# One matmul of 512 columns for the high weights in the feed-forward of block 2

**Profile.** How to read it: one execution, slowest core, us unless ns; L and a number is a source line. 1 busy time by engine, 2 the same in 40 slices (tenths; PEclk the granted TensorE clock), 3 DMA queues, 4 the chain that set the end, 5 groups by cost and what they waited for, 6 DMA issues and landing times. The chain is left out here.

```text
span 4287.8 us, 45097 instructions
## 1 busy us (share of the span) xinstructions
PE 3500.5 (82%) x15340; PEld 2255.3 (53%) x15340; DVE 2414.4 (56%) x5200; ACT 1344.6 (31%) x2779; POOL 1596.4 (37%) x1680
## 2 busy tenths in 40 slices
PE   7988878888887777777777677777789989999899
PEld 3855633233223223222576422222259979999699
DVE  3365646566556656554365655666445565655555
ACT  3264311112111111111365211111144554445553
POOL 0010456666666666666010466666610020000200
PEclk9999989999998898899888899998989999999999
DMA  5222489999999999999121799999944524545144
GB/s 195 98 81 99 145 315 394 403 411 393 392 407 365 359 366 354 355 352 363 59 99 69 287 357 365 354 369 354 358 184 170 188 78 159 184 159 186 70 169 156
DMA packets 246386, 1095.98 MB, mean 256 GB/s; under 512 B 27281, under 2 KB 30609, under 8 KB 227345
## 3 DMA queue, kind: packets, MB, share of 16 engines
q0 software_dynamic: 221184, 805.40, 48.9%
q1 hardware_dynamic: 24976, 287.73, 18.1%
HBM read 1091.97 MB, written 1.05 MB: 255 GB/s over the span
## 5 line engine op out<-in xcount | busy, mean ns | idle before, releaser
L1907 PE MATMUL ps<-v_rows,diagonal 128*128 128x512 f32 x3072 | 1577.6, 665 | 533.8 <-issue 199.9
L1787 DVE CUSTOM_DVE_ANT_0 u_rows<-u_rows,ps 128x1024 f32<-128x1024 f32 x768 | 931.9, 1221 | 843.5 <-DMA u_rows<-in_u,experts 673.6
L1907 PEld LDWEIGHTS ps<-v_rows,diagonal 128*128 128x128 f32 x3072 | 619.9, 211 | 1466.1 <-issue 1212.5
L1759 POOL DMA_INDIRECT v_rows<-in_v,experts x768 | 728.0, 948 | 559.1 <-issue 213.8
L1749 POOL DMA_INDIRECT u_rows<-in_u,experts x768 | 734.2, 956 | 349.8 <-issue 219.8
L1838 ACT ACTIVATE hidden<-hidden 128x2 f32<-128x2 f32 x384 | 77.8, 203 | 1829.5 <-DVEq L1789 922.3
L2989 DVE TENSOR_TENSOR weights_low<-ring,weights_high 128x1024 fp32r<-128x1024 f32 (+2 forms) x344 | 396.9, 1162 | 381.0 <-ACT weights_high L2982 379.9
L2620 PE MATMUL ps<-h_high,weights_high 128*128 128x256 f32 x1664 | 486.3, 292 | 17.4 <-DVE h_low L2497 15.3
L2620 PE MATMUL ps<-h_low,weights_high 128*128 128x256 f32 x1664 | 473.9, 285 | 0.0
L2620 PE MATMUL ps<-h_high,weights_low 128*128 128x256 f32 x1664 | 473.5, 285 | 0.0
L2982 ACT ACTIVATE weights_high<-ring 128x1024 fp32r<-128x1024 f32 (+2 forms) x344 | 337.3, 989 | 146.2 <-PE ps L2620 82.5
(11 more groups left out here) (364 smaller groups left out, 4356.1 us busy)
## 6 DMA issues: line engine op xcount, KB each, us to landing
ring<-in_ffn_gu SPq DMA_DIRECT2D x44, 2048.0 KB
ring<-in_w_in SPq DMA_DIRECT2D x26, 2048.0 KB
ring<-in_w_mod SPq DMA_DIRECT2D x24, 2048.0 KB
ring<-in_ffn_down SPq DMA_DIRECT2D x32, 1408.0 KB
ring<-in_peer_wq SPq DMA_DIRECT2D x8, 2048.0 KB
u_rows<-in_u,experts POOLq DMA_INDIRECT x768
v_rows<-in_v,experts POOLq DMA_INDIRECT x768
ring<-in_w_out SPq DMA_DIRECT2D x4, 2048.0 KB
```

The lines of the kernel that those rows point to most:

```text
L1759: pool.indirect_dma_start(self.VROWS[n % V_SLOTS][:, :], None, m.dram["v"], bass.IndirectOffsetOnAxis(ap=self.IDX[:, n:n + 1], axis=0)).th ...
L1787: dve.tensor_tensor_reduce(rows[:, :], rows[:, :], self.rows(), 1.0, 0.0, ALU.mult, ALU.add, self.HID[:, t % 2, s + r:s + r + 1])
L1907: mm = pe.matmul(self.A.ps[:, self.Y_BANK + half, :], self.DIAG[:, (g % DIAGONALS) * GROUP + r, :], rows[:, half * 512:(half + 1) * 512], ...
```

**Timings so far.**

- time, median of 3 runs: 4289.4 us (4287.87 to 4293.3)
- the profiled execution: 4289.55 us, span 4287.8 us
- busy of the span: PE, PEld, DVE, ACT, POOL: 3500.5, 2255.3, 2414.4, 1344.6, 1596.4 us
- matmuls of block 2's pieces started in 3590 to 3615 us: 210, granted clock 1.00, PE busy 25.00 us
- PE idle before block 2's matmuls: h_low 30.0 us (27 times), hidden_low 15.9 us (8), gated 6.4 us (24)
- part (L2748) and the add behind its drain (L2750): start at 3705.69 and 3706.18 us; 0.42 and 0.43 us long

**Task.**

```python
D_MODEL, SEQ, D_FF = 1024, 256, 2816

def swiglu_ffn(h, w_gate, w_up, w_down):
    return (jax.nn.silu(h @ w_gate) * (h @ w_up)) @ w_down

for l in range(DEPTH):            # DEPTH = 2
    x = x + 0.5 * swiglu_ffn(rms_norm_2(x, ffn1_norm[l]), ffn1_w_gate[l], ffn1_w_up[l], ffn1_w_down[l])
    ...                           # retention and latent attention
    x = x + 0.5 * swiglu_ffn(rms_norm_2(x, ffn2_norm[l]), ffn2_w_gate[l], ffn2_w_up[l], ffn2_w_down[l])
```

**Change tried.** In the gate-up and down jobs the high weights meet the high and the low half of the operand in one matmul of 512 columns that fills the whole bank; the two halves lie side by side in one tile for that. The low weights meet the high half in a matmul of 256 columns into the first half of the bank. VectorE adds the two halves of the bank with a reduction when it reads it, followed by a drain and by the operation that read the bank before.

```diff
 class Halves:
-    def __init__(self, m, high, low, source, gain=None):
-        self.m, self.high, self.low, self.source, self.gain = m, high, low, source, gain
+    def __init__(self, m, both, source, gain=None):
+        self.m, self.both, self.source, self.gain = m, both, source, gain
+        self.high, self.low = both[:, :, 0, :], both[:, :, 1, :]
...
+class Wide:
+    def whole(self, q):
+        return self.A.ps[:, self.bank(q), :].rearrange("p (s t) -> p t s", s=2)
+
+    def multiply(self, pe, q, h, l):
+        m, ks, both = self.m, self.chunks(q), self.operand.both
+        out = self.A.ps[:, self.bank(q), :]
+        if self.opens(q):
+            pe.wait_ge(m.psum_free.sem, self.products + self.output(q) + 1)
+        pe.wait_ge(m.split_low.sem, self.flow.low + self.first + q + 1)
+        for i, k in enumerate(ks):
+            if self.output(q) == 0:
+                self.operand.ready(pe, k)
+            pe.matmul(out, h[:, i, :], both[:, k, :, :].rearrange("p s t -> p (s t)"), start=(self.opens(q) and i == 0), stop=False)
+            mm = pe.matmul(out[:, 0:T], l[:, i, :], both[:, k, 0, :], start=False, stop=(self.ends(q) and k == ks[-1]))
+        mm.then_inc(m.piece_done.sem, 1)
...
-class GateUp(Rooted):
+class GateUp(Wide, Rooted):
...
-            dve.tensor_tensor(self.gated(i), self.psum(q), self.S.rstd, ALU.mult).then_inc(m.psum_free.sem, 1)
+            dve.tensor_reduce(self.gated(i), self.whole(q), AX_X, ALU.add)
+            dve.drain()
+            dve.tensor_tensor(self.gated(i), self.gated(i), self.S.rstd, ALU.mult).then_inc(m.psum_free.sem, 1)
             if i:
                 self.rest(dve, i - 1)
         else:
+            up = self.S.part[:, i % 2, :]
+            dve.tensor_reduce(up, self.whole(q), AX_X, ALU.add)
+            dve.drain()
             dve.wait_ge(m.silu_done.sem, self.silus + i + 1)
-            dve.tensor_tensor(self.gated(i), self.psum(q), self.gated(i), ALU.mult).then_inc(m.psum_free.sem, 1)
+            dve.tensor_tensor(self.gated(i), up, self.gated(i), ALU.mult).then_inc(m.psum_free.sem, 1)
...
-class Down(Job):
+class Down(Wide, Job):
...
-            dve.scalar_tensor_tensor(part, self.psum(q), 0.5, self.S.rstd, ALU.mult, ALU.mult)
+            dve.tensor_reduce(part, self.whole(q), AX_X, ALU.add)
+            dve.drain()
+            dve.scalar_tensor_tensor(part, part, 0.5, self.S.rstd, ALU.mult, ALU.mult)
...
-            self.hid = [m.sb(ffn, f"hidden_{part}", [P, KF, T], F32R) for part in ("high", "low")]
+            self.hid = m.sb(ffn, "hidden", [P, KF, 2, T], F32R)
...
-        self.halves = [m.sb(ctx, f"h_{part}", [P, KD, T], F32R) for part in ("high", "low")]
+        self.halves = m.sb(ctx, "h_halves", [P, KD, 2, T], F32R)
```

More of the change, by code:

```diff
@@ L2667, in __init__ @@
         m.hid_low.passed(KF)
-        self.high, self.low = S.hid
+        self.both = S.hid[:, :, :, :]
+        self.high, self.low = self.both[:, :, 0, :], self.both[:, :, 1, :]
     def columns(self, q):
@@ L3154, in behind @@
     def behind(layer, at):
-        return Behind(m, A, S, Halves(m, *S.halves, x, lambda k: par(layer, at, k)))
+        return Behind(m, A, S, Halves(m, S.halves[:, :, :, :], x, lambda k: par(layer, at, k)))
     def ffn(stats, following):
```

**After the run.** The kernel now needs 3.2% more time.

The changed kernel takes 4436.71 us (median of 9 runs, 4423.46 to 4446.94), the kernel before 4296.98 us over its 10 runs: a ratio of 1.0317, 95% interval 1.0296 to 1.0337. It is slower by about 140 us, and the forecast was 4415 us.

A forecast was written before the change was run, and what follows sets the result against it. The gate-up loop of split, subtraction, bank read and silu was taken to set the pace, not TensorE. Reductions +132 us, down products about 9 us back, longer ends +3 us: +126 us, 4415 us, range 4385 to 4450.

The forecast's parts named there:

- the ring, not TensorE, ended the gate-up jobs although TensorE looked full: Gate-up pieces: split, subtraction, bank read and silu wait on each other, 3.00 us a piece against TensorE's 2.86 us.
- The 210 matmuls in 25 us: Gate-up, TensorE's pace: taken as 0.119 us per matmul, so 24 matmuls or 2.86 us per piece.
- The 15.9 us of waiting for hidden_low: Start of the down product: TensorE's wait of 15.9 us, read as showing that the loop already ends last.
- the reduction costs 0.75 us for each of 176 pieces, 132 us: Gate-up loop: reduction 0.68 us plus drain 0.07 us lengthen each piece to 3.75 us; 4 stages x 44 pieces, +132 us.
- the wide matmul gives TensorE 14 ns for each of 2,112 groups, 30 us: TensorE: three matmuls of 0.36 us become two of about 0.35 us, some 14 ns per triple, 30 us in all.
- the down products, still TensorE's, would give back about 9 us: Down products: TensorE still sets the pace there, so the change gives back about 9 us.
- the longer ends of the jobs would cost 3 us: Stage ends: the longer ends of the four down products add 3 us.
- the sum of +126 us: Whole kernel: +132 us in gate-up, about 9 us back in the down products, 3 us more at their ends.
- The other side, 4265 us if the splits prepared ahead hid the reduction: Gate-up: TensorE stays full, gaining 30 us less 6 us at eight stage ends; chance 0.06 faster by over 0.2%.

**Why the prediction was right, and where its sizes were off.**

The cause of the measured slowdown is the place of the reduction in VectorE's program. In the gate-up jobs VectorE subtracts for piece q+4 before it reads the bank of piece q, ScalarE does silu or a copy behind that read, and its next split comes after that; so split, subtraction, read and silu form a ring that turns once per piece. The reduction and its drain made that turn 0.76 us longer, 3.00 to 3.76 us in the traces, and TensorE, which needs about 2.8 us for a piece, waited for the reads. The four gate-up jobs became 127.1 us longer, of 135.8 us in block 2.

*That the ring, not TensorE, ended the gate-up jobs although TensorE looked full* was right. With VectorE's two steps exchanged in the kernel before, and nothing else, the time fell to 0.9952 of it (0.9932 to 0.9973). TensorE's 99% in the kernel before (131.2 of 132 us in the first such job) came from the pieces that had been split ahead: in that job pieces 3 to 32 started 2.88 us apart, while the time from the end of a piece's subtraction to its first matmul shrank from about 5 us to 0.4; the last ones started 2.97 to 3.30 us apart, as the ring turns. What gave the ring away was the distance between two splits and TensorE's wait for the last hidden values. Two figures read for it were a little off. The 210 matmuls in 25 us include two that had started before, so they stand 0.120 us apart, and a piece takes 2.88 us and not 2.86. The 15.9 us of waiting for hidden_low add up the idle time before matmuls and before their weight loads, which overlap; TensorE's matmuls waited 7.6 us.

*That the reduction costs 0.75 us for each of 176 pieces, 132 us,* was right in mechanism and nearly in size: 0.74 us for each of the 172 steps between the first and the last read, 127 us. The first reads of the last three jobs stand behind a reduction too, 0.77 us where one job follows another directly, and so 2.3 us by estimate. The same reduction put into the kernel before, at the same place and with its matmuls of 256 columns, cost as much (ratio 1.032); put behind the read, where VectorE waits for the split, it cost nothing (1.0002).

*That the wide matmul gives TensorE 14 ns for each of 2,112 groups, 30 us,* was too much. It took the distance of a 512-column matmul, 0.227 us, from a stretch of block 1 that holds only such matmuls; ahead of a 256-column one it is 0.233. In gate-up the pair takes 0.351 us instead of the three's 0.360, 9 ns, in the down products 5 ns, and block 2 became 16.3 us shorter when the change was made to a kernel in which VectorE's two steps were already exchanged. In the change as made TensorE's gain in gate-up could not show, since the ring set the pace. The Trainium skill, "TensorE: Matmul & The Clock Gate", section "Back-to-back issue gap", gives N / 2.4 + 2.5 ns as the gap of an isolated matmul of N columns at the full clock, and says that a stream in which each matmul has its weight load goes by both. An estimate by the formula is 327.5 ns for three of 256 columns and about 325 for the pair, 2.5 ns less. This case's traces, at a granted clock of 1.00, do not agree with it: both groups take 26 to 33 ns longer, and the pair saves 9 ns.

*That the down products, still TensorE's, would give back about 9 us* failed: from first to last read they took 211.8 us before and 213.3 after. In the steady part of one such job an output takes 7.72 us instead of 7.83, which over 32 of them is 3.5 us. But their start was never TensorE's alone. TensorE comes to the last chunk of the first output before VectorE has made its hidden values, and waits; with the slower ring it waits twice as long (first job, before and after):

```profile
3312.54 0.39 PE L2620 MATMUL ps<-hidden_high,weights_high 128*128 128x256 f32 x1 [1.90 <-DVE hidden_low L2705]
```

```profile
3355.00 0.80 PE L2676 MATMUL ps<-hidden,weights_high 128*128 128x512 f32 x1 [3.71 <-DVE hidden L2733]
```

From the first to the last matmul the four down products took 263.8 us before and 273.9 after. In the two kernels with the exchange TensorE does not wait there, and they took 250.2 us with matmuls in threes and 246.7 in pairs.

*That the longer ends of the jobs would cost 3 us* was nearly right. The stretches between jobs grew by 7.1 us: 2.5 ahead of the first reads of the four down products, the estimated 2.3 ahead of first gate reads, and 2.3 that are left in the two long stretches of retention and attention, which the forecast did not have and whose cause stays open.

So the sum of +126 us stands against +135.8 in block 2. The missing 10 us are the down products (10.5 us) and those open 2.3 us, less the 3 us that the ring and the ends cost below the forecast; that these errors partly cancel is luck. The medians of whole runs differ by 140 us; the start of block 2, before which the change does nothing, differed by 10 us between the two profiled executions. The forecast also started from 4289.4 us, 7.6 us below the median over all runs of the kernel before.

*The other side, 4265 us if the splits prepared ahead hid the reduction,* did not come about by itself: they did not hide it, and taking it out of the ring did. With the bank read ahead of the subtraction the changed kernel ran at 0.9925 of the kernel before (0.9896 to 0.9954), about 4265 us on that scale. That the figure is the same is chance: of the 38 us that block 2 lost, 22 come from the exchange, which also makes the kernel before faster, and 16 from the wide matmuls.

**What to carry to other kernels.**

Where two engines take turns in the order of their programs, add up one full turn across both and set it beside the busiest engine's time per piece. Here an operation was charged in full inside that ring, and was free outside it, where it filled a wait, on an engine that was idle more than 40% of the time; and an engine that shows 99% busy may be living off a lead that is running out, as TensorE was here. Before adding work to such a ring, see whether exchanging two steps breaks it: here that was worth 174 us to the changed kernel and 22 us to the one before, by block 2 in the traces.

**What the runs showed of the hardware.**

A reduction of 512 elements to 256, with its two inputs 256 elements apart, took 0.685 us out of a PSUM bank and 0.70 us out of a constant table in SBUF, and one of 512 elements in block 1, 16 to a sum, 0.679 us; between these, source and stride made almost no difference. The Trainium skill, "VectorE: DVE Perf Modes", says in "The perf-mode tier table" that `tensor_reduce` has only its slowest rate from either memory. That 0.685 and 0.70 us are so close agrees with one rate for both; which rate it is, no run here shows. In the pairs a 512-column matmul started about 0.23 us ahead of its successor, and the 256-column one 0.12 us, so one instruction fewer per group (5 to 9 ns) was worth less than a tenth of a 256-column matmul's 0.12 us.
